# Rows of each 512 KB weight unit in another order in HBM, in an eight-core layer step

## The chip, the cores and the metric

One Trainium2 chip, all eight cores, one launch. The time is that of the slowest core in microseconds of device time. No core speaks to another: each computes its own token rows with a weight array of its own in its HBM, and cores 0 to 3 lie on one die, 4 to 7 on the other.

## The reference, cut to what matters

One layer of a streaming encoder for a prompt of 256 tokens and a sample of 64, in float32:

```python
h = x + merged(x) @ w_out       # three branches read RMSNorm(x) @ w_in, gated and summed
u = rmsnorm(h, g_ffn) @ w_up    # 2048 -> 2 x 5632, causal depthwise convolution of width 3
y = h + (silu(gate) * val) @ w_down   # 5632 -> 2048, then the final RMSNorm
```

Nearly all bytes are weights: w_in, w_mem_kv, w_branch, w_out, w_up and w_down, every one used by every core. The change touches only how these weights lie in HBM and how they are read.

## The kernel before, in words

**Units.** The weights are cut into `NU` units of 128 rows (SBUF partitions) by `UC` = 1024 float32, 512 KB each; eight of them fill only 688 columns. A unit is two tiles of 128 x 512 beside each other (four of 256 for the `mem` and `av` weights). `weight_units` builds the array `w` of shape (NU, 128, UC) on the host, so that each unit is one contiguous block in HBM and row p of it goes to partition p. `job_list` sets the order of the units: the input projections and branches first, then `out`, `up` (22 jobs of 8 units) and `down` (4 jobs of 22 units).

**Loading.** SyncE (SP) issues one DMA per unit, in order, at line 489. It writes into a ring of 10 buffers (`w_raw`), to which 10 more (`w_raw_more`) and 4 more (`w_raw_late`) are added once the space of the inputs is free, some 590 and 690 us in. Before an issue SP waits until the unit that held the buffer has been used (`w_used`, counted by TensorE). Each buffer has its own semaphore (`raw_in`), which counts 16 for a load.

**Work on a unit.** ScalarE casts it to `w_hi` (float32r, line 834, one of `NH` = 5 buffers), VectorE subtracts that from the raw values in place to give `w_lo` (line 1051), and TensorE multiplies by both parts: four matmuls of 512 columns a unit for the core's own 44 rows (with their hi and lo parts 88). TensorE waits for `w_lo` of each unit in order. Between units the engines do the steps that `schedule` attaches to unit numbers: evictions, transposes, attention, the convolution of the `up` results, norms.

**Other loads.** SP also loads `x_own`, `memT` (four of 512 KB, each 4 KB out of every 16 KB row, line 499), `xT` (two of 1280 KB, each 10 KB out of every 20 KB row, line 503), and for each `up` job a small `conv_state` (line 494) into a buffer for which it first waits. GpSimd issues the tables, caches and outputs.

Lines that the steps touch: the issue at 489 in `layer`, `BEFORE` and `SLOT` from `places`, `split` of ScalarE and VectorE (834, 1051), and the return of `weight_units`.

Of the kernel before, what the change touches and what calls it, by code (L numbers as in the profile page):

```python
# [21 lines left out]
P = 128  # L22
# [22 lines left out]
UC = 2 * NC  # L45
# [93 lines left out]
NU = max(j.last for j in JOBS) + 1  # L139
# [9 lines left out]
def places():  # L149

    x_used, a_used = job("mv", 1).last, job("out", 3).last
    until = [NU] * NR + [job("down").last] * 3 + [NU] * 2 + [job("out").first - 1] * (NX - 5) + [NU] * NA
    held = [None] * NR + [x_used] * NX + [a_used] * NA
    count = [0] * len(held)
    slot, before, times = {}, {}, {}
    for u in range(NU):  # L160

        n = min((n for n in range(len(held)) if u <= until[n]), key=lambda n: -1 if held[n] is None else held[n])
        count[n] += 1
        slot[u], before[u], times[u], held[n] = n, held[n], count[n], u
    return slot, before, times


SLOT, BEFORE, TIMES = places()
STATE_AT = {j.first + 3: j for j in JOBS if j.name == "up"}
FLOATS = {u: j.tiles * j.cols for j in JOBS for u in j.units}  # L170
# [145 lines left out]
def layer(nc, a, o):  # L316
    with ExitStack() as ctx:
# [129 lines left out]
        raw_in = [ctx.enter_context(nc.semaphore(f"raw_in{n}")) for n in range(NR + NX + NA)]  # L447
# [7 lines left out]
        def part_of(u, ring, more, late):  # L455
            n = SLOT[u]
            t, n = (ring, n) if n < NR else (more, n - NR) if n < NR + NX else (late, n - NR - NX)
            return t[:, n, 0:FLOATS[u]]

        def raw_of(u):  # L460
            return part_of(u, raw, raw_x, raw_a)
# [17 lines left out]
        @block.sync  # L479
        def _(sp):  # L480
            sp.dma_start(gcols[:, :, :].rearrange("p g k -> p (g k)"), a["gain_cols"]).then_inc(s.gains_in, 16)
            sp.dma_start(xo[:, :, :].rearrange("p k t -> p (k t)"), a["x_own"]).then_inc(s.x_in, 16)
            for j in range(NU):
                if BEFORE[j] is not None:
                    sp.wait_ge(s.w_used, BEFORE[j] + 1)
                if SLOT[j] >= NR + NX:

                    sp.wait_ge(s.out_states, 32)
                sp.dma_start(raw_of(j), a["w"][j][:, 0:FLOATS[j]]).then_inc(raw_in[SLOT[j]], 16)
                if j in STATE_AT:  # L490

                    up = STATE_AT[j]
                    sp.wait_ge(s.turned, up.n - 1)
                    sp.dma_start(gs[H2:H2 + 2, up.n % 2, :], a["conv_state"][up.i]).then_inc(s.state_in1 if up.i % 2 else s.state_in0, 16)
                if j == 4:
                    sp.dma_start(consts[:, :], a["consts"]).then_inc(s.consts_in, 16)
                if 0 <= j < 4 + 0:
                    n = j - 0
                    sp.dma_start(mem_raw[:, 4 * n:4 * n + 4, :].rearrange("p k t -> p (k t)"), a["memT"][:, n * 4 * NMEM:(n + 1) * 4 * NMEM])\
                      .then_inc([s.mem_in0, s.mem_in1, s.mem_in2, s.mem_in3][n], 16)  # L500
                if j in X_AT:
                    n = X_AT.index(j)
                    sp.dma_start(xc_raw[:, 8 * n:8 * n + 8, :].rearrange("p k t -> p (k t)"),
                                 a["xT"][:, n * 8 * T:(n + 1) * 8 * T]).then_inc(s.xc_in1 if n else s.xc_in0, 16)
            sp.wait_ge(s.z_out, 1)
            sp.dma_start(o["y"], zg[:, :, :]).then_inc(s.out_y, 16)
            sp.wait_ge(s.out_mem, 32)
            sp.wait_ge(s.out_k, 32)
            sp.wait_ge(s.out_v, 32)
            sp.wait_ge(s.out_idx, 32)  # L510
            sp.wait_ge(s.out_m, 32)
            sp.wait_ge(s.out_states, 32)
            sp.wait_ge(s.out_conv, 16)
            sp.wait_ge(s.out_y, 16)

        @block.tensor
        def _(pe):
# [152 lines left out]
            def gate_rows(_):  # L670
                pe.wait_ge(s.ctx_out, job("ak").n + 1)
                for b, c in ((1, C_IF), (2, C_IF + MH)):
                    for t, (t0, n) in enumerate(TILES):
                        last = turn_(M[b][0:MH, t0:t0 + n], ak[0:n, t, c:c + MH])
                last.then_inc(s.if_turned, 1)

            def index_key(_):

                pe.wait_ge(s.i_roped, 1)
                pe.wait_ge(s.gates, 1)  # L680
                for t, (t0, n) in enumerate(TILES):
                    last = turn_(M[0][0:64, t0:t0 + n], ak[0:n, t, C_IK:C_IK + 64])
                last.then_inc(s.ikeyT, 1)
                pe.wait_ge(s.cachek_in, 96)
                for t, (t0, n) in enumerate(TILES):
                    last = mm(M[1][0:H2, 0:IH], sel2[0:n, t, :], ak[0:n, t, C_IW:C_IW + IH], t == 0, t == 2)
                last.then_inc(s.iw_psum, 1)
# [53 lines left out]
            def row_cols(_):  # L741
                pe.wait_ge(s.rows, 1)
                pe.wait_ge(s.q_lo, 4)
                for t, (t0, n) in enumerate(TILES):
                    for q, row in enumerate((rows3[0:MH, 0, :], rows3[0:MH, 1, :], rows3[0:MH, 2, :], g_i[0:MH, :])):
                        c = t * 4 * MH + q * MH
                        last = turn_(M[0][0:n, c:c + MH], row[:, t0:t0 + n])
                last.then_inc(s.cols_T, 1)
# [852 lines left out]
def chunk_units(w, k):  # L1601

    n = w.shape[0] // (k * P)
    return w.reshape(n, k, P, w.shape[1]).transpose(0, 2, 1, 3).reshape(n, P, k * w.shape[1])


def weight_units(x):
    w_in, w_mem, w_br = x["w_in"][0], x["w_mem_kv"][0], x["w_branch"][0]
    w_out, w_up, w_down = x["w_out"][0], x["w_up"][0], x["w_down"][0]

    ak = np.concatenate([w_in[:, O_AK:O_AV], w_in[:, O_IK:O_IK + 64], w_in[:, O_IF:O_AQ], w_in[:, O_IK + 64:O_CQ]], axis=1)
    starts = {"cq": O_CQ, "mq": O_MQ, "mk": O_MK, "mv": O_MV, "mo": O_MO, "aq": O_AQ, "av": O_AV, "iq": O_IQ, "g": O_G}
    units = np.zeros((NU, P, UC), np.float32)
    for j in JOBS:
        c = slice(j.i * NC, j.i * NC + NC)
        if j.name == "ak":
            w = ak
        elif j.name in starts:
            w = w_in[:, starts[j.name] + j.i * NC:starts[j.name] + j.i * NC + j.cols]
        elif j.name == "up":  # L1620
            c0 = j.i % 2 * FF + j.i // 2 * NC
            w = w_up[:, c0:c0 + NC]
        elif j.name[0:2] == "br":
            w = w_br[int(j.name[2])][:, c]
        else:
            w = {"mem_k": w_mem[:, 0:1024], "mem_v": w_mem[:, 1024:2048], "out": w_out, "down": w_down}[j.name][:, c]
        units[j.units, :, 0:j.tiles * j.cols] = chunk_units(w, j.tiles)
    return units


def lay_out(x):

    tokens = np.concatenate([x["x_prompt"][0], x["x_sample"][0]])
    gains = np.stack([x["g_mix"][0], x["g_mem"][0], x["g_ffn"][0], x["g_final"]])
    conv = np.concatenate([x["conv_w"][0], x["conv_b"]])

    state = x["state_ffn_conv"][0, 0].reshape(2, 2, FB, NC).transpose(2, 1, 0, 3).reshape(2 * FB, 2, NC)
    return {
        "w": weight_units(x), "xT": row_tiles(tokens.T), "memT": row_tiles(x["mem_prompt"][0].T),
        "gain_cols": gains.reshape(4, KT, P).transpose(2, 0, 1).reshape(P, 4 * KT),  # L1640
        "conv_cols": conv.reshape(4, 8 * FB, P).transpose(2, 0, 1), "conv_state": state,
        "m_state": x["state_mlstm_m"][0].T, "if_bias": np.stack([x["b_igate"][0], x["b_fgate"][0]], axis=1),
        "cache_mem_kT": x["cache_mem_k"][0, 0].reshape(NMEM, 2 * CHD, P).transpose(2, 1, 0),
        "cache_mem_v": x["cache_mem_v"][0, 0].reshape(2, P, CHD * 256).transpose(1, 0, 2),
        "cache_dsa_kT": x["cache_dsa_k"][0, 0].transpose(2, 1, 0), "cache_dsa_v": x["cache_dsa_v"][0, 0].reshape(PAST, 256),
        "cache_dsa_kidxT": x["cache_dsa_kidx"][0, 0].T,
        "C_state_T": np.concatenate([x["state_mlstm_C"][0, 0].transpose(2, 0, 1),
                                     x["state_mlstm_n"][0, 0].T[:, :, None]], axis=2)}
# [40 lines left out]
```

## Time and profile before

| | |
|---|---|
| median of 2 runs | 1108.24 us (1106.71 to 1109.78) |
| the profiled execution's own time | 1115.87 us |
| its span, slowest core (core 0) | 1114.1 us |
| spans of the eight cores | 1097.6 to 1114.1 us |
| granted TensorE clock, mean over a core | 0.921 to 0.944 of full |
| busy: TensorE, VectorE, ScalarE | 963.0, 880.7, 734.3 us |
| DMA of core 0 | 321.74 MB, 289 GB/s over the span |

The busy times are those of one core. A share of DMA is the mean busy share of its 16 DMA engines. The two regimes of the kernel differ, so averages over the span say little: read it by stretches of time.

### The profile page before, as it was taken

The numbers are of one execution on the slowest core, as the hardware profiler recorded it, in microseconds if no ns is written. First come the engines' busy times: TensorE is split into PE (matmuls) and PEld (weight loads), VectorE is DVE, ScalarE is ACT, GpSimd is POOL, SyncE is SP. The second block draws the span as 40 slices with busy tenths as digits, with TensorE's granted clock in tenths as the row PEclk, the third lists the DMA queues.
The fourth block names the chain that finished last, engine by engine and source line by source line (L and its number), as shares of the span: only waits on it lengthen the run. The fifth ranks groups of instructions, "written<-read, shape, count | busy, mean of one in ns | idle before, by whom it ended". The sixth has DMA issues, their size and how long they took to land.

```text
span 1114.1 us, 12723 instructions; the slowest of 8 cores (1097.6 to 1114.1 us)
## 1 busy us (share of the span) xinstructions
PE 963.0 (86%) x4385; PEld 673.0 (60%) x4385; DVE 880.7 (79%) x1082; ACT 734.3 (66%) x964; POOL 107.3 (10%) x110
## 2 busy tenths in 40 slices
PE   3879889999987999999999998878877777777786
PEld 1768766767866777777777665545544444434343
DVE  5986798667674889667665999888888898887785
ACT  3665654566684665656643887878888787776674
POOL 5500392000060000000020000000000000000000
PEclk9999877886998999999997999888998899999988
DMA  8899976688896798888859999999999999999994
GB/s 274 289 334 316 318 260 212 224 283 240 254 314 194 229 285 258 265 241 266 254 173 314 316 334 311 338 323 343 327 328 337 326 333 333 326 339 327 323 344 148
DMA packets 88711, 321.74 MB, mean 289 GB/s; under 512 B 10375, under 2 KB 10579, under 8 KB 88136
## 3 DMA queue, kind: packets, MB, share of 16 engines
q1 hardware_dynamic: 86200, 312.69, 86.9%
q0 software_dynamic: 2448, 8.25, 2.4%
q8 instruction: 35, 0.57, 0.2%
q14 instruction: 28, 0.23, 0.1%
HBM read 316.48 MB, written 4.42 MB: 288 GB/s over the span
## 4 chain that ended last, share of the span: by engine, by line
PE 48%; DMA 24%; DVE 19%; ACT 4%; issue 3%; POOL 1%; SPq 0%; ACTq 0%; DVEq 0%; POOLq 0%
PE bank L519 47%; DMA w_raw<-in_w 16%; DVE w_lo L1051 10%; DMA w_raw_late<-in_w 5%; DVE w_lo_more L1051 3%; ACT w_hi L834 2%; DMA w_raw_more<-in_w 2%; DVE w_lo_late L1051 1%; DMA cache_v<-in_cache_dsa_v 1%; PE bank L522 1%; ACT conv L922 1%; DVE conv L1182 1%; DVE conv L1176 1%; DVE mem_lo L1062 0%; POOL ak_and_small L1421 0%
## 5 line engine op out<-in xcount | busy, mean ns | idle before, releaser
L1051 DVE TENSOR_TENSOR w_lo<-w_raw,w_hi 128x1024 fp32r<-128x1024 f32 (+1 forms) x449 | 555.1, 1273 | 137.0 <-ACT w_hi L834 134.1
L834 ACT CAST w_hi<-w_raw 128x1024 fp32r<-128x1024 f32 (+1 forms) x449 | 456.6, 1041 | 184.9 <-PE bank L519 110.2
L519 PE MATMUL bank<-w_hi,h_parts 128*88 128x512 f32 x352 | 157.1, 446 | 54.8 <-DVE w_lo L1051 26.4
L519 PE MATMUL bank<-w_hi,x_own_parts 128*88 128x512 f32 x336 | 145.4, 433 | 25.6 <-DVE w_lo L1051 24.8
L519 PE MATMUL bank<-w_lo,x_own_parts 128*88 128x512 f32 x336 | 141.9, 422 | 0.0
L519 PEld LDWEIGHTS bank<-w_hi,h_parts 128*88 128x88 f32 x352 | 59.4, 169 | 113.8 <-DVE w_lo L1051 42.9
L1051 DVE TENSOR_TENSOR w_lo_more<-w_raw_more,w_hi 128x1024 fp32r<-128x1024 f32 x83 | 98.7, 1222 | 11.4 <-ACT w_hi L834 10.7
L834 ACT CAST w_hi<-w_raw_more 128x1024 fp32r<-128x1024 f32 x83 | 85.2, 1048 | 18.9 <-DMA w_raw_more<-in_w 17.1
L519 PE MATMUL bank<-w_hi,y_parts 128*84 128x512 f32 x176 | 76.7, 436 | 23.9 <-DVE w_lo L1051 15.1
L519 PEld LDWEIGHTS bank<-w_hi,x_own_parts 128*88 128x88 f32 x336 | 56.5, 168 | 55.7 <-DVE w_lo L1051 19.8
L1051 DVE TENSOR_TENSOR w_lo_late<-w_raw_late,w_hi 128x1024 fp32r<-128x1024 f32 x56 | 67.2, 1222 | 12.7 <-ACT w_hi L834 12.1
L519 PE MATMUL bank<-w_lo,h_parts 128*88 128x512 f32 x180 | 76.3, 424 | 0.0
L519 PE MATMUL bank<-w_hi,x_hi 128*128 128x512 f32 (+2 forms) x192 | 72.8, 379 | 1.2 <-DVE k_tokens L1113 1.2
L519 PE MATMUL bank<-w_hi,x_lo 128*128 128x512 f32 (+2 forms) x192 | 71.0, 370 | 0.0
L834 ACT CAST w_hi<-w_raw_late 128x1024 fp32r<-128x1024 f32 x56 | 58.2, 1047 | 19.4 <-DMA w_raw_late<-in_w 18.2
L519 PE MATMUL bank<-w_lo,x_hi 128*128 128x512 f32 (+2 forms) x192 | 70.8, 369 | 0.0
L519 PEld LDWEIGHTS bank<-w_lo,x_own_parts 128*88 128x88 f32 x336 | 56.9, 169 | 21.7 <-issue 2.4
L519 PEld LDWEIGHTS bank<-w_hi,y_parts 128*84 128x84 f32 x176 | 27.6, 157 | 64.1 <-DVE w_lo L1051 32.7
L519 PEld LDWEIGHTS bank<-consts,out_tokens 88*128 88x128 f32 x296 | 40.9, 202 | 11.9 <-ACT out_tokens L866 4.4
L519 PE MATMUL bank<-w_lo,y_parts 128*84 128x512 f32 x110 | 46.1, 419 | 0.0
L519 PE MATMUL bank<-mem_hi,w_hi 128*128 128x256 f32 x128 | 38.1, 298 | 8.1 <-DVE mem_lo L1062 7.9
L519 PE MATMUL bank<-consts,out_tokens 88*128 88x44 f32 x296 | 39.3, 286 | 5.7 <-issue 3.2
(329 smaller groups left out, 1546.7 us busy)
## 6 DMA issues: line engine op xcount, KB each, us to landing
w_raw<-in_w SPq DMA_DIRECT2D x441, 512.0 KB, 8.4
w_raw_more<-in_w SPq DMA_DIRECT2D x83, 512.0 KB, 13.9
w_raw_late<-in_w SPq DMA_DIRECT2D x56, 512.0 KB, 16.5
w_raw<-in_w SPq DMA_DIRECT2D x8, 344.0 KB, 5.4
x_raw<-in_xT SPq DMA_DIRECT2D x2, 1280.0 KB, 9.5
mem_raw<-in_memT SPq DMA_DIRECT2D x4, 512.0 KB, 12.3
mem_kT<-in_cache_mem_kT POOLq DMA_DIRECT2D x1, 1024.0 KB, 13.1
cache_mem_v<-in_cache_mem_v POOLq DMA_DIRECT2D x1, 1024.0 KB, 16.8
```

Source lines behind the costliest of these rows:

```text
L519: return pe.matmul(out, lhsT, rhs, start=first, stop=last)
L522: return pe.transpose(out, in_, ident[0:in_.shape[0], 0:in_.shape[0]])
L834: act.copy(whi[:, u % NH, 0:FLOATS[u]], raw_of(u)).then_inc(s.w_hi, 1)
L922: act.activation(cb[:, j.i % 2, f, :], in_[:, f, HALO:R], ACT.Identity, bias=ccols[:, 3, k:k + 1], scale=ccols[:, 2, k:k + 1])
L1051: dve.tensor_tensor(lo_of(u), raw_of(u), f32(whi[:, u % NH, 0:FLOATS[u]]), ALU.subtract).then_inc(s.w_lo, 1)
L1176: own_.did(dve.scalar_tensor_tensor(c[:, f, :], u[:, f, 1:R - 1], ccols[:, 1, k0 + f:k0 + f + 1], c[:, f, :], ALU.mult, ALU.add))
L1182: last = dve.scalar_tensor_tensor(c[:, f, :], u[:, f, 0:R - 2], ccols[:, 0, k0 + f:k0 + f + 1], c[:, f, :], ALU.mult, ALU.add)
```

## The change

Each unit's 128 rows are written in another order: the row of partition 4a + b lies at place 32b + a, for a from 0 to 31 and b from 0 to 3. The unit stays one contiguous block. The load at line 489 reads with an access pattern of three dimensions (32 steps of one row, 4 steps of 32 rows, the row itself), so that every partition gets the row that it got before. The host's layout is not part of the time.

```diff
-                sp.dma_start(raw_of(j), a["w"][j][:, 0:FLOATS[j]]).then_inc(raw_in[SLOT[j]], 16)
+                rows = a["w"][j][:, 0:FLOATS[j]].rearrange("(b a) c -> a b c", b=4)
+                sp.dma_start(raw_of(j), rows).then_inc(raw_in[SLOT[j]], 16)
@@ weight_units
-    return units
+
+    return units.reshape(NU, P // 4, 4, UC).transpose(0, 2, 1, 3).reshape(NU, P, UC)
```

## Rows read from the trace of the kernel before

**Rows 1.** The page, DMA busy tenths and GB/s in 40 slices of 27.9 us, core 0

```profile
DMA  8899976688896798888859999999999999999994
GB/s 274 289 334 316 318 260 212 224 283 240 254 314 194 229 285 258 265 241 266 254 173 314 316 334 311 338 323 343 327 328 337 326 333 333 326 339 327 323 344 148
```

**Rows 2.** Busy table by stretch, core 0; a row is start:end, then its length

```profile
core 0: us, PE busy (x) PEld busy (x) DVE busy (x) ACT busy (x) POOL busy (x), PEclk, DMA share, GB/s
60.00:600.00 540.00, 514.15 (x2531) 398.42 (x2531) 398.27 (x423) 318.06 (x418) 73.23 (x74) 0.91 0.83 259
612.00:697.00 85.00, 78.44 (x377) 52.15 (x376) 83.13 (x104) 69.23 (x88) 2.22 (x4) 0.98 0.98 320
697.00:1104.00 407.00, 321.75 (x1257) 185.97 (x1256) 347.57 (x503) 314.28 (x417) 0.55 (x1) 0.93 0.98 327
```

**Rows 3.** Chain of waits by line: 60 to 600 us, then 697 to 1104 us

```profile
by line: PE bank L519 80.0%; DVE w_lo L1051 6.8%; issue 2.4%; DMA w_raw<-in_w 2.1%; DMA cache_v<-in_cache_dsa_v 1.6%; PE bank L522 1.6%; ACT w_hi L834 0.9%; POOL ak_and_small L1421 0.6%; POOL ak_and_small L1420 0.6%; POOL rotating L1417 0.5
...
by line: DMA w_raw<-in_w 38.2%; PE bank L519 17.9%; DMA w_raw_late<-in_w 13.7%; DMA w_raw_more<-in_w 5.7%; DVE w_lo L1051 5.0%; ACT w_hi L834 4.0%; issue 3.8%; DVE w_lo_late L1051 2.6%; DVE w_lo_more L1051 2.1%; ACT conv L922 2.1%; DVE conv
```

**Rows 4.** ACT's waits: 697 to 1104 us, and the last row 60 to 600

```profile
ACT w_hi L834 <- DMA w_raw<-in_w: 41.9, 79, 1.7
ACT w_hi L834 <- DMA w_raw_late<-in_w: 18.2, 38, 1.5
ACT w_hi L834 <- DMA w_raw_more<-in_w: 16.7, 35, 1.2
...
ACT w_hi L834 <- DMA w_raw<-in_w: 8.9, 8, 4.8
```

**Rows 5.** Tile w_raw_late, 697 to 1104 us: issues in ns, time to landing

```profile
L489 SPq DMA_DIRECT2D w_raw_late<-in_w x52: 328/592/3940, 719.5 to 1070.3; - x52
...
DMA to landing us min/median/max: 10.2/16.4/21.1
```

**Rows 6.** Busy table of line 1051 alone, 697 to 1104 us; x is the count

```profile
697.00:1104.00 407.00, 304.71 (x257) 0.93 0.98 327
```

**Rows 7.** Busy table of core 0, the last of three such windows

```profile
900.00:1000.00 100.00, 76.30 (x298) 43.00 (x299) 86.47 (x131) 77.22 (x106) 0.55 (x1) 0.95 0.99 332
```

**Rows 8.** Windows of 4 us: four of core 0, then four of core 1

```profile
16.00:20.00 4.00, 1.85 (x4) 0.74 (x4) 3.97 (x3) 1.53 (x2) 3.74 (x3) 1.00 0.94 282
28.00:32.00 4.00, 3.34 (x10) 1.74 (x8) 4.00 (x3) 3.88 (x5) 3.92 (x2) 1.00 1.01 352
88.00:92.00 4.00, 4.00 (x32) 3.73 (x31) 2.55 (x3) 2.58 (x3) 1.07 (x2) 1.00 0.99 388
104.00:108.00 4.00, 4.00 (x25) 3.12 (x24) 2.56 (x3) 2.00 (x2) 0.00 (x0) 1.00 0.96 305
...
16.00:20.00 4.00, 1.50 (x4) 0.53 (x2) 3.96 (x4) 1.60 (x2) 3.73 (x3) 1.00 1.02 335
28.00:32.00 4.00, 2.01 (x4) 0.89 (x4) 4.00 (x4) 3.98 (x5) 3.84 (x3) 0.50 1.01 356
88.00:92.00 4.00, 4.00 (x30) 3.67 (x29) 3.50 (x4) 2.25 (x3) 0.00 (x0) 1.00 0.72 226
104.00:108.00 4.00, 4.00 (x29) 3.47 (x29) 2.78 (x4) 3.06 (x3) 0.00 (x0) 1.00 1.03 309
```

**Rows 9.** Two neighbouring windows of core 0

```profile
1050.00:1060.00 10.00, 7.04 (x24) 3.26 (x24) 7.35 (x6) 6.39 (x7) 0.00 (x0) 0.96 1.00 288
1060.00:1070.00 10.00, 8.24 (x27) 4.16 (x27) 7.88 (x7) 6.83 (x8) 0.00 (x0) 0.87 1.01 352
```

**Rows 10.** POOL's issues in order of time (start, us): a rearranged operand

```profile
333.09 0.73 POOL L1442 DMA_DIRECT2D out_k<-ak_and_small  x1
```

**Rows 11.** SP's waits, 697 to 1104 us

```profile
SPq L494 <- PE bank L519: 153.1, 20, 9.7
SPq L489 <- PE bank L519: 94.1, 114, 4.5
```

**Rows 12.** Chain of waits by line, 0 to 60 us

```profile
by line: DMA w_raw<-in_w 37.2%; DVE w_lo L1051 24.8%; PE bank L519 14.5%; issue 5.4%; DVE own_square_sum L1069 4.6%; DVE mem_lo L1062 4.6%; DVE x_own_square L1066 4.2%; ACT w_hi L834 3.5%; SPq L499 0.7%; SPq L489 0.7%; SPq L482 0.7%; SPq L4
```

## The prediction

> **What bounds the kernel now.** I read the page first, from the top: the busy slices and the DMA line [rows 1]. From about 600 us (slice 22) to the end the 16 DMA engines are busy for nine tenths or more of each slice and move 311 to 344 GB/s; before that they mostly aren't, and move 173 to 334. So there are two regimes, and only one of them can feel how fast a weight row is read.
>
> The busy table by stretch makes this a number [rows 2]. From 60 to 600 us PE is busy 514.15 of 540 us and the DMA share is 0.83. From 697 to 1104 us PE is busy 321.75 of 407, VectorE (DVE) 347.57, ScalarE (ACT) 314.28, and the DMA share is 0.98. The chain of waits, cut to these stretches, agrees [rows 3]: from 60 to 600 us it is 80.0% PE and 2.1% weight transfers; from 697 to 1104 us the transfers into the three groups of weight buffers hold 38.2 + 13.7 + 5.7 = 57.6% of it. Between them, 612 to 697 us, the DMA engines are as busy but DVE is busy 83.13 of 85 us, above its share of either neighbour: a faster transfer is worth little there.
>
> What a weight transfer holds up is seen in ACT's waits from 697 to 1104 us [rows 4]: 41.9 + 18.2 + 16.7 = 76.8 us before the casts of line 834, in 152 short waits. From 60 to 600 us the same wait is 8.9 us. The transfers are asked for early enough: SP issues each one 10.2 to 21.1 us before it lands, 16.4 in the median [rows 5], which at 1.58 us a unit is a queue ten units deep. So it is throughput that binds, not latency or SP.
>
> How fast it goes: 257 units of 512 KB [rows 6] in 407 us are 134.7 MB, or 1.58 us a unit; the windows of 100 us between 700 and 1000 say 332 to 333 GB/s at a share of 0.99 to 1.00 [rows 7]. That is the figure the change is about.
>
> **Who limits the 332.** The four-microsecond windows of cores 0 and 1 [rows 8] speak of a limit that the two share. From 88 to 92 us core 1 has its engines busy for 0.72 of the time and moves 226 GB/s, and core 0 moves 388. From 28 to 32 us both are busy and give 352 + 356 = 708. An engine can therefore do 388/16 = 24 GB/s, and in the long stretch it does 332/16 = 21. The loss is behind the engines, on the side of the memory, which is the side that the change touches.
>
> The rate also is not even: 288 GB/s from 1050 to 1060 us and 352 from 1060 to 1070, both at full share [rows 9]. The program does the same thing in both.
>
> **The change, part by part.** The bytes, the number of row pieces (128 of 4 KB per unit), the order of units, all waits and all work of PE, ACT, DVE and POOL stay. Two things change.
>
> First, SP's instruction reads a source of three dimensions instead of two. Its cost now is 0.328 us at the least [rows 5]. The nearest rows with a rearranged operand are POOL's, 0.73 us [rows 10], so the extra dimension costs between 0 and 0.73 - 0.33 = 0.40 us; I take 0.1, nearer to SP's own rows than to another engine's. In the long stretch that is hidden: 257 x 0.73 = 188 us of 407 even at the upper end, while SP stands waiting for freed buffers for 153.1 + 94.1 us [rows 11]. The cover is gone only at the start, where some five weight issues come back to back before the first cast: 0 to 2 us, taken as 0.5.
>
> Second, the address pattern. If the partitions go to the engines in groups of four, two neighbouring groups read rows 16 KB apart at one moment now and 4 KB apart afterwards, and one engine's next row lies 4 KB on now and 128 KB on afterwards. No row shows which engine reads which row; the Trainium skill (DMA: Bandwidth & Descriptors, "The descriptor swizzle") has it in just such groups of four partitions, which no run here shows. What the new pattern does to the rate no row shows either, so I bound it. Each 1% of rate is worth 1% of the time that the chain depends on it: the 400 us from 697 to the last landing, 4.0 us, plus 0.2 us for the transfers in the chain of the first 60 us (37.2% of 60, 22 us, [rows 12]).
>
> The upper bound of a gain is the best that a pair holds while both are full: 708 for two by the four-microsecond windows, 352 for core 0 by both tables [rows 8, 9]. 400 x (1 - 332/352) = 22.7 us, with the start 24 us. DVE would not stop it: its 348 us of work fit in 377.
>
> The bound of a loss comes from rows whose addresses lie further apart. From 16 to 20 us half of the traffic is mem_raw, whose rows of 4 KB are 16 KB apart for one engine and 64 KB from group to group; the pair moves 282 + 335 = 617 GB/s. From 104 to 108 us it is x_raw, rows of 10 KB at 20 KB: 305 + 309 = 614. Pure weights give 708 at their best [rows 8] and 664 by twice the long stretch's 332. That is 7 to 13% lower; a full stretch at 10% lower, 300 GB/s, costs 400 x (332/300 - 1) = 43 us, and some 4 us more in the DVE stretch and the start.
>
> These rows tell that spacing can matter, not which spacing: distance between engines (smaller after the change, good) or an engine's own run (shorter after it, bad). Both move at once here, in opposite ways. And with ten units queued the engines need not be at the same row, so "at the same time" may hold only loosely, and then neither counts. Between the ends I take 0% for the rate. The sum is 0 for the pattern and +0.5 us for the issue. The profiled execution took 1115.87 us (span 1114.1 and 1.8 around it); the median shown is 0.993 of that, 1108.24 us, so the forecast on the median is 1108 to 1109.
>
> **The rivals.**
>
> *Fewer collisions, faster (0.34).* Eight engines then read one stretch of 32 KB instead of two engines doing so. For it: the slower windows are those with the wider spacing, and the rate swings between 288 and 352 at full share, so something is there to win. Against: the best the pair shows is 6% above the mean. It ends at 1108 - 24 = 1084 us with everything won, about 1096 with half. By the 358 GB/s per core of the Trainium skill (HBM Reference, "Specifications (TRN2)") the same sum would give 400 x (1 - 332/358) = 29 us, an estimate of 1079 us; no window of ten microseconds read here reaches that rate.
>
> *An engine's own run is broken, slower (0.22).* Each engine now reads 16 KB in one piece over four rows; afterwards every row is a fresh place. It ends on the other side: 1155 us at 300 GB/s. It decides against "within 2%" from a rate of 318 GB/s (4.3% lower) on, since then 22 us are lost. For it: mem_raw is the one load with such jumps. Against: it jumps over rows that it leaves to a later transfer, whereas a unit is read whole within microseconds. The Trainium skill (DMA: Bandwidth & Descriptors, "Latency and other measured facts") tells that row pitches at large powers of two slow HBM copies, 207 GB/s at 512 KiB where full rate is 214; were 128 KB to cost that 3%, an estimate is 13 us more. No run here shows it.
>
> *The change doesn't do what it says (0.02).* The split over the engines follows the operand's dimensions, and a source of 32 x 4 rows might be split otherwise than one of 128. With half the engines at their best of 24 GB/s a core would move 194 GB/s and the 321.7 MB would take 1658 us. The Trainium skill (DMA: Bandwidth & Descriptors, "Why a DMA increments its semaphore by 16 and not by 1") takes the largest count up to 16 that divides both outer dimensions; 32 and 128 both allow 16.
>
> **How the numbers follow.** The rest, 0.42, is the forecast: rate within 1%, 1104 to 1112 us. Changes under 2% are about what a measurement of this kernel can't tell from none. Of the gain's 0.34, 0.12 lies beyond 2% (it needs nearly all of the bound); of the loss's 0.22, 0.14 does, and the 0.02 too. So faster 0.12, within 2% 0.72, slower 0.16. The range reaches to the end of the gain, 1084, and half-way into the loss, 1138 (some 309 GB/s: 30 us over the 404 that count), which leaves about 0.08 below, for a gain beyond its bound or the mis-set scale, and 0.12 above. The likeliest's own range is 1104 to 1112.
>
> **What the profile after would show.** The GB/s of 700 to 1000 us at 329 to 336 if the forecast holds; towards 350 with ACT's 76.8 us of waits down to about 50 if collisions were the loss; under 318 and those waits over 100 us if the run counted. The stretch from 60 to 600 us must keep its length in every case but the last. A median SP issue above 0.73 us where SP isn't held up, or landings in fewer pieces, would show a mis-sized first part. I am wrong if the rate moves by more than 4.3% down or 5.5% up.

## The result, and the profile after

The changed kernel is slower. Its median is 1123.07 us over 23 runs (1116.82 to 1164.21) beside 1115.65 us over 22 runs of the kernel before; the ratio is 1.0076, 95% interval 1.0049 to 1.0103, some 8.5 us. In some executions the cores of one die were granted a lower clock and the whole took some per cent longer (the 1164 us above); every ratio here leaves such executions out. Two more comparisons gave 1.0106 (1.0045 to 1.0167) and 1.0072 (1.0051 to 1.0094).

A single profiled execution doesn't show this: the span after is 1113.8 us, 0.3 us under that of before, since executions of one kernel spread by more than that loss of 8 us. The page of the changed kernel, core 1, its lines of DMA share and GB/s by slice (against [rows 1]):

```profile
DMA  9899986789995788778759999999999999999994
GB/s 272 260 321 309 306 277 198 230 302 292 300 293 178 253 260 274 255 250 274 231 192 320 319 321 321 331 329 330 320 330 319 336 329 331 332 327 332 327 329 141
```

From slice 22 on it looks as before (319 to 336 now, 311 to 344 then). The first slices are lower: 272, 260, 321, 309, 306 where [rows 1] has 274, 289, 334, 316, 318. The busy table by stretch of the same core, columns as in [rows 2]:

```profile
60.00:600.00 540.00, 513.08 (x2552) 399.17 (x2551) 399.29 (x424) 320.92 (x421) 73.11 (x74) 0.92 0.82 264
697.00:1104.00 407.00, 320.52 (x1246) 186.99 (x1244) 344.34 (x494) 310.88 (x414) 0.55 (x1) 0.92 0.98 323
700.00:800.00 100.00, 78.88 (x300) 48.25 (x299) 84.76 (x142) 79.88 (x118) 0.00 (x0) 0.88 0.99 330
800.00:900.00 100.00, 77.56 (x321) 46.25 (x320) 89.64 (x149) 82.07 (x120) 0.00 (x0) 0.95 1.00 326
900.00:1000.00 100.00, 78.15 (x303) 44.12 (x302) 85.91 (x129) 75.86 (x105) 0.55 (x1) 0.93 1.01 330
```

The figure that the prediction watched, GB/s between 700 and 1000 us, is 330, 326 and 330 on this core, 329 in the mean, where the forecast had 329 to 336. In the mean of the eight cores it is 331.4, and 331.2 in a second profile of the changed kernel, for 332.2 and 332.8 in two of the kernel before: 0.2 to 0.5% less. The load's issues (line, queue, count, ns at the least/in the median/at the most) did change. Before, and then changed:

```profile
L489 SPq DMA_DIRECT2D w_raw<-in_w x449: 327/328/3977, 1.7 to 1081.6; - x150
```

```profile
L490 SPq DMA_DIRECT2D w_raw<-in_w x449: 534/535/3569, 1.7 to 1082.9; - x150
```

535 ns in the median where it was 328: the third dimension costs SP 0.21 us an issue. ACT's waits for weights, 697 to 1104 us, against [rows 4]:

```profile
ACT w_hi L835 <- DMA w_raw<-in_w: 49.2, 79, 2.8
ACT w_hi L835 <- DMA w_raw_late<-in_w: 18.4, 33, 2.2
ACT w_hi L835 <- DMA w_raw_more<-in_w: 16.8, 32, 2.3
```

Together 84.4 us for 76.8, on another core and short of the 100 that a loss by the rate was to show.

**Where the time goes.** I needed a measure that doesn't depend on how the rest of an execution goes. ScalarE casts the units in order, so the start of the cast of unit n, read off each core's timeline and averaged over the eight cores, is the kernel's progress. Profile of before, of after, and of a second profile of each:

```
unit            before   before, 2nd   after   after, 2nd   (us, mean of 8 cores)
 15              46.4       46.3        47.5      47.4
 20              57.1       57.1        60.7      61.1
 60             135.4      135.2       140.1     140.9
130             284.8      281.4       284.7     289.3
380 to 587      328.7      328.4       328.1     328.2
```

The last row is the time from the cast of unit 380 to that of unit 587. By unit 60 the changed kernel is 5 us late both times, while these pairs of profiles of one kernel agree within 1 us. Between units 80 and 130 (180 to 290 us) two executions of either kernel part by some 4 us for another reason: TensorE is busy all but always there, and the clock that it was granted differs. Mean of eight cores, it is 0.90 and 0.92 of the full 2.4 GHz in the two that fall back there (before, after 2nd) and 0.95 and 0.96 in the two that don't, so for part of the stretch it is at the lower of its two levels. Core 0 of the profile before, and then of its second profile:

```profile
180.00:290.00 110.00, 107.40 (x452) 79.40 (x451) 75.00 (x89) 65.19 (x90) 1.44 (x2) 0.78 0.79 245
```

```profile
180.00:290.00 110.00, 106.47 (x499) 79.06 (x498) 82.45 (x96) 70.63 (x97) 1.44 (x2) 0.92 0.85 265
```

452 matmuls against 499, at 0.78 against 0.92. That is the spread of one kernel, and it hides the 5 us in the spans. 

Units 380 to 587, most of the stretch in which the transfers were the bound, take the same time. So the 5 us sit where I had put almost nothing.

The same in GB/s: the busy table of core 0 over 10 to 80 us and two windows in it, kernel before, and one row of its second profile:

```profile
10.00:80.00 70.00, 51.03 (x277) 39.30 (x277) 58.13 (x64) 41.99 (x56) 31.11 (x27) 0.97 0.95 315
52.00:56.00 4.00, 4.00 (x31) 3.62 (x30) 3.02 (x3) 1.41 (x2) 0.00 (x0) 1.00 1.00 337
64.00:68.00 4.00, 4.00 (x30) 3.51 (x29) 3.45 (x10) 2.99 (x5) 0.00 (x0) 1.00 0.99 338
```

```profile
10.00:80.00 70.00, 53.27 (x276) 42.29 (x275) 54.03 (x61) 41.15 (x55) 30.61 (x27) 0.95 0.96 308
```

The changed kernel, core 0, the same three windows:

```profile
10.00:80.00 70.00, 52.47 (x262) 42.58 (x263) 52.88 (x57) 37.70 (x51) 31.16 (x27) 0.85 0.96 296
52.00:56.00 4.00, 4.00 (x27) 3.62 (x26) 2.36 (x2) 1.54 (x2) 0.00 (x0) 0.81 0.98 262
64.00:68.00 4.00, 3.80 (x19) 3.83 (x20) 3.33 (x6) 2.00 (x4) 0.00 (x0) 0.55 0.95 259
```

The engines are as busy (0.96 against 0.95) and move less, in dips of a few microseconds (262 for 337, 259 for 338). From 64 to 68 us five of the eight cores are under 290 GB/s, where before all are at 317 or more. The mean of the eight cores over 10 to 80 us is 313 GB/s in both profiles of before, 301 and 298 after; one 4 KB piece takes 198 ns in the mean in both of before, 206 and 208 after.

TensorE's clock also differs over these 70 us (0.97 against 0.85 on core 0; 0.93 and 0.94 against 0.90 and 0.88 in the mean of eight). It isn't what slows the loads: of two kernels below, both at 0.92 there, one moves 313 GB/s (`e1_old_order_3d`) and the other 295 (`e5_far_run`).

### The profile page after: what moved, and what is told of

The parts are those of the page before. It is cut to its first block, busy times and chain, and to the rows that moved or that the text cites. A ratio compares the mean times of both kernels' runs of the same rounds, so it can differ in the third digit from the quotient of the medians.

```text
span 1113.8 us, 12723 instructions; the slowest of 8 cores (1098.9 to 1113.8 us)
## 1 busy us (share of the span) xinstructions
PE 961.9 (86%) x4385; PEld 675.4 (61%) x4385; DVE 880.5 (79%) x1082; ACT 734.6 (66%) x964; POOL 108.2 (10%) x110
## 4 chain that ended last, share of the span: by engine, by line
PE 48%; DMA 23%; DVE 15%; ACT 6%; issue 4%; POOL 1%; SPq 1%; ACTq 0%; DVEq 0%; POOLq 0%
PE bank L520 47%; DMA w_raw<-in_w 20%; DVE w_lo L1052 7%; ACT w_hi L835 3%; DVE w_lo_more L1052 3%; DMA w_raw_late<-in_w 2%; DVE w_lo_late L1052 1%; ACT conv L923 1%; DMA cache_v<-in_cache_dsa_v 1%; PE bank L523 1%; DVE conv L1183 1%; DVE conv L1177 1%; SPq L490 1%; SPq L500 0%; ACT out_tokens L871 0%
## 5 line engine op out<-in xcount | busy, mean ns | idle before, releaser
L520 PE MATMUL bank<-mem_hi,w_hi 128*128 128x256 f32 x128 | 40.7, 318 | 8.4 <-DVE mem_lo L1063 8.4
L520 PEld LDWEIGHTS bank<-w_hi,x_hi 128*128 128x128 f32 x192 | 36.9, 192 | 9.3 <-DVE k_tokens L1114 1.6
```

The costliest lines, as they stand in the source:

```text
L520: return pe.matmul(out, lhsT, rhs, start=first, stop=last)
```

## The experiments

All are edits of line 489 and the layout behind it. Ratios are against the kernel before on the same chip.

### Is it the issue or the addresses?

`e1_old_order_3d`: the rows in the old order, but the pattern kept in three dimensions by 256 bytes of space behind each four rows.

```diff
+                rows = a["w"][j][:, 0:4 * UC].rearrange("a (b c) -> a b c", b=4)[:, :, 0:FLOATS[j]]
@@ weight_units
+    out = np.zeros((NU, P // 4, 4 * UC + 64), np.float32)
+    out[:, :, 0:4 * UC] = units.reshape(NU, P // 4, 4 * UC)
```

> The rows lie in the old order (partition p's row at place p), but the 32 groups of four rows have a gap of 256 bytes behind each, so that the source can't be folded into two dimensions: the load is issued with the same form of pattern as after the change, at addresses almost those of before. In the trace after the change SP's shortest issue of a weight unit is 534 ns, where it was 328, and the rate in the long stretch is the same within 1%. Theory A (the dearer issue on SP costs the 0.8%): issue 0.53 us here too, ratio to the kernel before 1.005 to 1.010. Theory B (the addresses of the new order cost it): ratio 0.997 to 1.003, whatever the issue costs.

`e4_issue_slower`: the kernel before with `for _ in range(6): sp.sem_inc(s.u_conv, 1)` ahead of the load.

> The kernel before, with six increments of a semaphore that nobody reads ahead of each weight issue on SP: 2-dimensional loads, old order, and SP taken for longer per unit, estimated at 0.1 to 0.3 us from its gap of some 0.04 us between two issues. Theory A (time of SP per issue): ratio 1.004 to 1.010, near to that of the changed kernel. Theory B (addresses): 0.998 to 1.002. A third, C (the load itself starts or ends later because the pattern of three dimensions is made into row pieces more slowly, not because SP is taken): 0.998 to 1.002 here, but 1.005 to 1.010 for the old order in three dimensions.

Beside them, the changed kernel and the kernel before against itself:

> The changed kernel once more, beside the others on one chip. Both theories: 1.005 to 1.010. If it comes out at 1.000 to 1.003, the 0.8% depends on the chip or the session, and neither theory has much to explain.

> The kernel before against itself, to see what the comparison can tell: 0.997 to 1.003 by both theories. Its interval is the bound under which the other ratios mean nothing.

Measured: old order in three dimensions 1.0004 (0.9969 to 1.0040); slower issue 1.0040 (1.0005 to 1.0076); changed kernel 1.0106 (1.0045 to 1.0167); before against itself 1.0043 (1.0012 to 1.0073). The last is a warning: its forecast was 0.997 to 1.003, and a kernel differs from itself by 0.4%, so a smaller difference isn't one here. The slower issue, over the 0.998 to 1.002 of Theories B and C, lies on that bound. The weight issues of e1:

```profile
L490 SPq DMA_DIRECT2D w_raw<-in_w x449: 534/535/3265, 1.7 to 1072.4; - x150
```

It pays the 0.53 us per issue in full and is not slower; unit 60 comes at 134.6 us. In e4's timeline of SP (start, us, line) four issues take 2.76 us, 0.69 each, gap included:

```profile
704.09 2.76 SPq L491 DMA_DIRECT2D w_raw_more<-in_w  x4
```

and unit 60 comes at 135.8. Theories A and C wanted 1.005 or more for e1, and fall: SP's time per issue is hidden, as the prediction had it. The addresses cost the time.

### Which part of the new addresses?

One profiled execution each, with unit 60 as the measure. `e5_far_run` interleaves four units, so that the distance between groups stays 16 KB and only a group's own run is broken:

```diff
+                q = j % 4
+                rows = a["w"][j // 4][:, UC * q:UC * q + FLOATS[j]].rearrange("(b a) c -> a b c", b=4)
@@ weight_units
+    return units.reshape(NU // 4, 4, P // 4, 4, UC).transpose(0, 3, 2, 1, 4).reshape(NU // 4, P, 4 * UC)
```

> Measure for this and the next three: the start of ScalarE's cast of unit 60, mean of the eight cores. It is 135.4 and 135.2 us in two profiles of the kernel before, 134.6 with the old order in three dimensions and 140.1 and 140.9 in two of the new order: the loss of 5 us arises there, ahead of the stretch in which TensorE's clock makes the runs differ. Here the rows of four units are interleaved: neighbouring groups of four partitions read 16 KB apart as before, but one group's next row lies 512 KB on instead of 4 KB. Theory N (neighbours close together are what costs): 134.5 to 136. Theory R (the broken run of one group costs): 139 to 142.

`e6_new_132k` is the changed kernel with one row of space behind each block of 32 rows:

```diff
+                rows = a["w"][j].rearrange("(b a) c -> a b c", b=4)[0:32, :, 0:FLOATS[j]]
@@ weight_units
+    out = np.zeros((NU, 4, P // 4 + 1, UC), np.float32)
+    out[:, :, 0:P // 4] = units.reshape(NU, P // 4, 4, UC).transpose(0, 2, 1, 3)
```

> The new order with four empty rows' worth of space: the four blocks of a unit lie 132 KB apart instead of 128 KB, a distance that is no power of two. Neighbouring groups still read 4 KB apart. Theory P (the power of two from block to block costs): unit 60 at 134.5 to 136.5 us. Theories N and R: 139 to 142, as in the new order.

`e7_old_20k` is e1 with 4 KB of space in place of 256 bytes:

> The old order, with a gap of 4 KB behind each group of four rows: groups read 20 KB apart instead of 16 KB, one group's rows run on as before. Theories N and R: unit 60 at 134.5 to 136 us, no different. If the 16 KB between groups already collides, it comes earlier, at 130 to 134, and this would be a layout that beats both kernels.

Measured (mean of eight cores; before on this chip 1108.2 us):

```
                              unit 60   GB/s 10-80 us   time
e5  16 KB, 512 KB              140.5        295         1130.0
e6  4 KB, 132 KB               134.9        313         1106.7
e7  20 KB, run kept            135.3        312         1107.1
(before: 16 KB, run kept       135.2        313)
(after: 4 KB, 128 KB           140.1        301)
```

The first figure of a row is the distance between groups, the second that between a group's rows. E5 came where Theory R had it, in 139 to 142 us. But its 512 KB are a power of two as well, and e6 settles both theories at a stroke: neighbours are read 4 KB apart and the run is broken, as in the changed kernel, and the loss is gone. So it's neither closeness (N) nor the broken run (R) but a distance, and 4 KB more behind each block takes the loss away. The distance meant is the 128 KB between the blocks. E6 changes one more with it, that from unit to unit, from 512 to 528 KB; no run changes that alone. With the rows in the old order 512 KB from unit to unit cost nothing. E7 says that the old order had no such loss to win back. The busy table of core 4, 10 to 80 us, for the changed kernel:

```profile
10.00:80.00 70.00, 50.26 (x259) 40.28 (x260) 50.83 (x56) 37.26 (x51) 31.03 (x27) 0.88 0.94 295
```

and for e6 on the same core:

```profile
10.00:80.00 70.00, 50.86 (x272) 40.28 (x272) 53.89 (x61) 39.92 (x54) 32.09 (x27) 0.90 0.95 307
```

The fourth run, `e8_order_b8`, was meant as a half-way order, `rearrange("(b a) c -> a b c", b=8)`:

> An order between the two: the row of partition 8a + b at place 16b + a. Two groups of four partitions share an a, so four neighbouring rows instead of eight are read at a time, and one group's next row lies 64 KB on. Theory N: half way, unit 60 at 136 to 139 us. Theory R (the run is broken in the same way): 139 to 142, as in the new order.

It took 1272.7 us, a seventh more, which none of the theories had. It is taken up below.

### Is 132 KB free, and would it win?

> The new order with blocks 132 KB apart once more, now timed. Theory P (the distance of 128 KB between the blocks costs the 0.8%, and reading neighbours at one time is worth nothing): ratio to the kernel before 0.997 to 1.003, unit 60 at 134.5 to 136 us. If neighbours did help and the 128 KB hid it: 0.99 to 0.997. Theories N and R: 1.005 to 1.010.

Measured: 0.9996 (0.9976 to 1.0016), and 1.0005 (0.9986 to 1.0024) as f4 on another chip. Unit 60 comes at 137.6 us in both, where 134.5 to 136 was forecast from another chip. Free, and no faster: with the 128 KB out of the way, reading neighbouring rows at the same time is worth nothing that can be measured. No run points to a layout that beats the kernel before.

`e12_new_pad256` puts 256 bytes behind each block instead of a row:

> The new order with only 256 bytes behind each block of 32 rows (128 KB + 256 B from block to block). If the bits of an address under 4 KB already decide which part of the memory is asked, the collision goes: unit 60 at 134.5 to 136.5 us. If it needs a distance of a row or more: 139 to 142 us, as in the new order.

Unit 60 at 140.5 us, 297 GB/s over 10 to 80 us, 1122.8 us in one execution: there is a loss. On its chip the layouts without loss (e9, and e11 below, which has the old order in these units) come to unit 60 at 137.6 and 137.9 us and move 306, so it is 2.8 us late and 3% slower, where the changed kernel was 5 us and 4 to 5% on the first chip. One 4 KB piece takes 211 ns in the mean, in e9 and e11 205 and 203. 256 bytes are too few, 4 KB are enough; between them nothing was tried, and the changed kernel itself didn't run on this chip.

### In which part of the kernel?

`e11_new_late` has the new order for units 330 to 587 alone (`if j >= 330:` ahead of the rearrangement, and the same slice of the array):

> The new order for units 330 to 587 alone, which are read from some 670 us on; the others as before the change. In the profiles of the changed kernel units 380 to 587 take 328.0 and 328.1 us, before it 328.4 and 328.7. Theory E (the new order costs only in the first 140 us): unit 60 at 134.5 to 136 us, units 380 to 587 in 327.5 to 329.5 us, total within 3 us of the two profiles of before, 1105 to 1116 us. Otherwise it is later than those by 5 us or more.

It missed: 1128.5 us, and units 380 to 587 took 335.4 us where e9 took 332.8 on the same chip. Since chips differ, the halves were timed beside the whole and the 132 KB layout on one chip:

> The new order for units 0 to 329 alone. Theory E (the cost arises in the first 140 us): ratio 1.004 to 1.009, that is nearly all of the changed kernel's, and unit 60 later by 4 to 6 us than with blocks 132 KB apart. Theory W (it arises wherever the DMA engines limit, in the long stretch above all): 1.000 to 1.004.

> The new order for units 330 to 587 alone. Theory E: 0.998 to 1.002, units 380 to 587 within 1 us of the 132 KB layout's. Theory W: 1.003 to 1.008, and units 380 to 587 take 2 to 5 us longer, as the single look at this kernel had it on its chip (335.4 us where the 132 KB layout took 332.9).

> The changed kernel again, on the chip of the next three. The chips differ (unit 60 was cast at 135 us on one and at 137.7 on another with layouts that cost nothing), so the parts below need it and the 132 KB layout beside them. All theories: 1.005 to 1.010.

> The new order with blocks 132 KB apart, the profile that the other three are held against. Both theories: 0.998 to 1.002.

```
                       ratio (95%)                   unit 60   units 380-587
f1  all units          1.0072 (1.0051 to 1.0094)      142.0       330.7
f2  units 0 to 329     1.0047 (1.0034 to 1.0060)      140.4       329.3
f3  units 330 to 587   1.0028 (1.0009 to 1.0048)      134.2       330.3
f4  132 KB, all        1.0005 (0.9986 to 1.0024)      137.6       330.3
```

The halves add up: 0.47 + 0.28 = 0.75% for 0.72%. But the second, 0.28%, is under the 0.4% by which the kernel before differed from itself, and lies between the two theories (0.998 to 1.002, and 1.003 to 1.008); only the first is clear, and it is Theory E's. Two thirds of the loss, 5 us, come before unit 330, and by the progress they are there by unit 60. The busy table of core 0, 10 to 80 and 64 to 68 us, for f1:

```profile
10.00:80.00 70.00, 49.03 (x252) 39.45 (x253) 50.38 (x55) 36.35 (x49) 31.19 (x27) 0.83 0.98 288
64.00:68.00 4.00, 2.19 (x10) 2.22 (x11) 3.16 (x4) 2.38 (x5) 0.00 (x0) 0.50 0.94 198
```

and for f3, whose early units lie as before:

```profile
10.00:80.00 70.00, 52.09 (x277) 41.40 (x277) 57.69 (x64) 41.90 (x56) 32.09 (x27) 0.93 0.98 321
64.00:68.00 4.00, 3.95 (x20) 3.98 (x21) 3.38 (x8) 3.60 (x5) 0.00 (x0) 0.57 1.00 329
```

288 and 198 GB/s against 321 and 329. The other third, 3 us, belongs to the late units, and the profiles bear it out. From the cast of unit 330 to that of unit 587, f1 and f3 take 413.0 and 412.8 us, f2 and f4 409.0 and 411.3 (mean of eight cores). Units 330 to 380 alone, which the table leaves out, take 82.3 and 82.6 us against 79.7 and 81.0. From 700 to 1000 us f1 and f3 both move 329 GB/s, f2 and f4 both 331, 0.7% more; e11 moved 324 where e9 moved 328. So the long stretch loses too, a little. How much of it falls on units 380 to 587 stays open: they are no slower in f1 and f3 than in f4, and were in e11. F4's unit 60 at 137.6 us, 3.4 us after f3's in a layout that costs nothing over the whole, shows how far one profile may be off.

### Is it the power of two?

`g1_far_512k` is e5 again; `g2_far_516k` puts one 16 KB step behind each of its blocks, 528 KB from block to block (its label has another figure).

> The four-unit interleave once more (neighbouring groups 16 KB apart, one group's next row 512 KB on), timed, as the whole for the next run. Its single look was 1130.0 us beside 1108.2, unit 60 at 140.5 us, 325 GB/s in the long stretch instead of 333. Theory P (distances of a power of two cost, the more the larger): ratio 1.015 to 1.022.

> The same interleave with 16 KB behind each block, so that the blocks lie 528 KB apart (512 KB and 16 KB), not a power of two. Neighbours 16 KB apart as before, the run of a group broken as in the last. Theory P: ratio 0.997 to 1.004, 331 to 334 GB/s in the long stretch on a chip like the first. Theory R, or a cost of reading over a larger region: 1.015 to 1.022 as in the last.

Measured: 1.0155 (1.0083 to 1.0228) and 1.0073 (1.0042 to 1.0103). The second lies between Theory P's range and Theory R's: the 16 KB take away half of the loss. From 800 to 900 us the busy table of core 4 says, for g1 and then for g2,

```profile
800.00:900.00 100.00, 78.57 (x307) 46.63 (x305) 87.80 (x147) 80.15 (x117) 0.00 (x0) 0.90 0.99 323
```

```profile
800.00:900.00 100.00, 80.78 (x321) 48.97 (x322) 90.09 (x149) 81.02 (x119) 0.00 (x0) 0.91 1.00 331
```

so in the long stretch the rate comes back, while over 10 to 80 us it does not (298 and 299 GB/s, mean of eight cores, for 313). What costs time there stays open: distance as such, or another coincidence of addresses. So 4 KB more cure the loss at 128 KB, but that a power of two is all that costs isn't shown for 512 KB.

### The order with b = 8

`e10_old_16x8` has the old addresses, written as 16 groups of 8 rows:

```diff
+                rows = a["w"][j][:, 0:8 * UC].rearrange("a (b c) -> a b c", b=8)[:, :, 0:FLOATS[j]]
```

> The old order, written as 16 groups of 8 rows with 256 bytes behind each group. The order with b = 8 ran at 1272.7 us, 272 GB/s in the long stretch. It differs in two things from the others: its blocks lie 64 KB apart, and its pattern has an outer dimension of 16. Theory D (the outer dimension of 16 gives each DMA engine other rows of SBUF and that costs): 1240 to 1300 us here too, though the addresses are those of before. Theory P (the distance of 64 KB): 1105 to 1115 us.

1293.4 us. The busy table of its core 4:

```profile
10.00:80.00 70.00, 45.73 (x213) 35.42 (x214) 47.15 (x50) 33.61 (x43) 30.62 (x27) 0.93 1.03 264
800.00:900.00 100.00, 74.45 (x258) 43.72 (x256) 76.32 (x125) 68.67 (x97) 0.00 (x0) 0.85 1.03 279
```

279 GB/s with all engines busy, at nearly the addresses that cost nothing in e1 (which has the same 256 bytes, behind four rows):

```profile
800.00:900.00 100.00, 78.91 (x311) 47.79 (x311) 87.97 (x148) 82.16 (x120) 0.00 (x0) 0.90 1.00 334
```

Theory D's time is met: the shape of the pattern, 16 x 8 instead of 32 x 4, costs 16% (1293.4 us where the kernel before takes 1116.8 on that chip). No engine stands idle. Each 4 KB piece takes longer, 238 ns in the median against 159 in e1 (core 4, 800 to 900 us). Why it does, no run shows; that 16 x 8 deals other rows to the engines is the guess it was tried on.

## Why the prediction was wrong

**The step that failed** is "Between the ends I take 0% for the rate", and with it "The sum is 0 for the pattern". The term measured +0.7 to +1.1% of the time, 8 to 12 us. It was put at nothing because two effects of opposite sign were left to cancel or not to count, while the distance of 128 KB itself had no term in the sum. On the 1108.24 us from which the forecast starts the ratio gives 1116.7, 4.7 us above the end of its own range of 1104 to 1112. The start was off too: that median is of 2 executions, and with 22 the kernel before takes 1115.65. The wide range, 1084 to 1138, holds the 1123.07 that came, and the loss is under 2%, where 0.72 of the chance lay; with a range set for a gain that didn't come and a loss of another cause, that is no merit of the sum.

**The second failed step** is the reach of the rate: "4.0 us, plus 0.2 us for the transfers in the chain of the first 60 us" for each 1%. The second price was too small. Over 10 to 80 us the rate fell by 4 to 5% (313 to 301 and 298) and that cost 5 us, 1 us for each 1%. In the long stretch the rate fell by 0.2 to 0.7%, at the 4.0 us for each 1% some 1 to 3 us, which the other third of the loss (f3) doesn't contradict. The 0.2 came from the chain of waits [rows 12], in which only the pieces waiting for data count as transfers. Over 0 to 140 us of the kernel before it gives them 16.0%:

```profile
by line: PE bank L519 44.3%; DMA w_raw<-in_w 16.0%; DVE w_lo L1051 15.8%; issue 7.1%; ACT w_hi L834 4.4%; DVE mem_lo L1062 3.5%; DVE own_square_sum L1069 2.0%; DVE x_own_square L1066 1.8%; DVE mem_row_rms L1091 1.3%; ACT out_tokens L870 0.4
```

But the casts, subtractions and matmuls between them start when data come, and so can move with them; the DMA share of 0.95 over 10 to 80 us was the sign that the start leans on its loads. The 5 us that came with the lower rate say so; the chain itself doesn't.

**The rival "an engine's own run is broken"** had the right side and the wrong cause. What costs is the distance: 128 KB costs 0.8%, 4 KB more cure it (e6, e9, f4) and 256 bytes don't (e12). The Trainium skill (DMA: Bandwidth & Descriptors, "Latency and other measured facts") has a rule for copies within HBM at row pitches from 512 KiB on: large powers of two slow them down, some KiB of padding cure it and 192 B don't. The loads at 128 KB agree with that rule (1.0005 and 0.9996 padded by 4 KB, a loss left with 256 bytes); those at 512 KB agree in half, 1.0155 without padding and still 1.0073 with 16 KB. The prediction had the rule as an aside, with an estimate of 13 us for 128 KB, and the loss was 8 to 12 us; that estimate put all of it into the long stretch, where less than half arose, so its nearness is luck. The evidence that I used for the rival, the slow windows with mem_raw and x_raw [rows 8], doesn't carry: e6 breaks the run as well and loses nothing. I never asked what is special in 32 rows of 4 KB.

**The rival "fewer collisions"** is out: 0.9996 and 1.0005 with the collision removed. The swing between 288 and 352 GB/s [rows 9], read as something to win, isn't won by the order of the rows. The bound for it, 708 GB/s for a pair, adds windows of two cores [rows 8] that are each counted from the core's own first instruction; no row shows that they are the same four microseconds.

**"The change doesn't do what it says"** got 0.02 for a split that differs. For 32 x 4 it didn't happen. E8 and e10 show that a shape can cost much one step on, at 16 x 8 (1272.7 and 1293.4 us). The Trainium skill (DMA: Bandwidth & Descriptors, "Why a DMA increments its semaphore by 16 and not by 1") allows 16 engines there too, and e10's busy share of 1.03 agrees: none is missing, each piece is slower.

**The issue** was sized at +0.1 us and measured +0.21, inside its bounds of 0 to 0.40. Its cover held: e1 pays it and is at 1.0004.

**A slip in the sums.** The mark of 318 GB/s for a loss of 22 us takes the 4 us of the other stretches whole, though they belong to a rate of 300. By the prediction's own figures 318 costs 400 x (332/318 - 1) = 18 us and some 2 more, and 22 us are lost at about 316. Nothing hung on it.

## What to carry to other kernels

When a layout is changed, work out every distance that the load steps over, and try some padding where one is a large power of two: at 128 KB a row of it is free here (0.9996 and 1.0005) and its absence cost 0.8%; at 512 KB 16 KB brought 1.55% down to 0.73%. Read what a rate is worth from the DMA share of each stretch, the start included, not from the pieces of the chain that are labelled as transfers. And where executions differ by more than the effect, compare the progress of a fixed unit over all cores: 5 us were plain in single profiles that had equal spans. Use several profiles for less: two kernels without a loss there, f3 and f4, were 3.4 us apart at unit 60.

## What the runs showed of the hardware

- A load's shape alone can cost 16%: 16 groups of 8 rows ran at 279 GB/s and 1293 us, 32 groups of 4 at nearly the same addresses at 334 GB/s (core 4, 800 to 900 us) and 1108.5 us. A 4 KB piece took 238 ns in the median for 159.
- A third dimension in the source takes SP's issue from 0.328 to 0.535 us in the median.
- In one 512 KB load, blocks 128 KB apart lower the rate over 10 to 80 us by 4 to 5% (313 to 301 and 298 GB/s); 132 KB don't (313), 128 KB and 256 B do (297 for 306).
- The loss is far smaller in the long stretch: 0.2 to 0.7% of the rate between 700 and 1000 us (331.4 and 331.2 GB/s for 332.2 and 332.8; 329 for 331 on another chip). Why, no run shows.
- Chips differ by as much as the change: the kernel before had a median of 1107.2 us on one and 1116.8 on another.
